# The gate row multiplied ahead of the scatter in a mixture of experts, and the last normalisation split by tile

## The edit

An expert's result is multiplied by the gate row by VectorE as it leaves PSUM, into `y_scaled`; ScalarE's copy and VectorE's subtraction read that instead of PSUM. `y_sum` begins as alpha x instead of zero, so that behind the last scatter it holds the sum that is normalised. The last scatter reports each tile of each half, and a new function adds, measures, normalises and releases tile 0 and tile 1 in an interleaved order; each tile is stored on its own. The second branch, taken only when an expert has more than 128 tokens, is changed to match and is left out of the diff here.

```diff
+    y_scaled = x_rows
+    z_row2 = Carve(y_low_at).take(NT, D)
+    zeros = xu.rearrange("p k n -> p (k n)")
...
-        link(dve.memset(y_sum[:, :, :], 0.0))
-        dve.tensor_copy(scatter, y_sum[:, 0, 0:NT * P])
-        dve.tensor_copy(y_low, y_sum[:, 1, :])
-        dve.tensor_copy(y_part, y_sum[:, 1, :]).then_inc(half_lowered, 2)
+        link(dve.memset(zeros, 0.0))
+        dve.tensor_copy(scatter, zeros[:, 0:NT * P])
+        dve.tensor_copy(y_low, zeros)
+        dve.tensor_copy(y_part, zeros).then_inc(half_lowered, 2)
+        dve.wait_ge(x_ready, NT * 9)
+        dve.tensor_scalar(y_sum[:, :, :], x[:, :, :], ALPHA, None, ALU.mult).then_inc(moe_base, 1)
...
+        dve.wait_ge(moe_base, 1)
+        dve.wait_ge(lnp_landed, lnp_count(9))
...
     def lower_y_dve(dve, e, half):
         cols = slice(half * 512, (half + 1) * 512)
         dve.wait_ge(half_copied, 2 * e + (half + 1))
-        dve.tensor_tensor(y_low[:, cols], acc(0, half), y_part[:, cols], ALU.subtract).then_inc(half_lowered, 1)
+        dve.tensor_tensor(y_low[:, cols], y_scaled[:, cols], y_part[:, cols], ALU.subtract).then_inc(half_lowered, 1)
...
     def last_scatter_pe(pe):
         pe.wait_ge(xg_ready, 2 * (EXPERTS + 1))
         for half in range(2):
-            scatter_pe(pe, EXPERTS, half)
+            pe.wait_ge(half_lowered, 2 * EXPERTS + (half + 1))
+            for t in range(NT):
+                for part in (y_part, y_low):
+                    mm = pe.matmul(bank((6, 4)[half] + t), scatter[:, t * P:(t + 1) * P], part[:, half * 512:(half + 1) * 512],
+                                   start=part is y_part, stop=part is y_low)
+                mm.then_inc(last_scattered, 1)
 
     def expert_act(act, e):
         r = Pass("moe", 1, e)
         ffn_act(act, r)
         for half in range(2):
-            act.wait_ge(*((half_done, e + 1) if half == 0 else (halves_used, r.halves + FFN_HALVES)))
-            act.copy(y_part[:, half * 512:(half + 1) * 512], acc(0, half)).then_inc(half_copied, 1)
+            cols = slice(half * 512, (half + 1) * 512)
+            act.wait_ge(half_scaled, 2 * e + (half + 1))
+            act.copy(y_part[:, cols], y_scaled[:, cols]).then_inc(half_copied, 1)
...
         ffn_dve(dve, step, r)
         for half in range(2):
+            cols = slice(half * 512, (half + 1) * 512)
+            dve.wait_ge(*((half_done, e + 1) if half == 0 else (halves_used, r.halves + FFN_HALVES)))
+            dve.tensor_tensor(y_scaled[:, cols], acc(0, half), lnp[:, 2, cols], ALU.mult).then_inc(half_scaled, 1)
+        for half in range(2):
             lower_y_dve(dve, e, half)
...
+    def last_dve(dve, step):
+
+        def link(ins):
+            ins.then_inc(*step.one())
+            dve.wait_ge(*step.now())
+
+        def added(t, half):
+            part = slice(half * 512, (half + 1) * 512)
+            dve.wait_ge(last_scattered, NT * half + t + 1)
+            link(dve.scalar_tensor_tensor(z[:, t, part], bank((6, 4)[half] + t), late_gate[:, t, EXPERTS:EXPERTS + 1],
+                                          y_sum[:, t, part], ALU.mult, ALU.add))
+
+        def measured(t, half):
+            dve.bn_stats(bn[:, t, half, :], z[:, t, half * 512:(half + 1) * 512]).then_inc(*step.one())
+
+        def spread_of(t):
+            dve.wait_ge(*step.now())
+            dve.bn_aggr(mv[:, t, :], bn[:, t, :, :].rearrange("p a b -> p (a b)")).then_inc(var_ready, 1)
+
+        def center(t):
+            dve.wait_ge(var_ready, NT * 9 + t + 1)
+            dve.scalar_tensor_tensor(z[:, t, :], z[:, t, :], mv[:, t, 0:1], lnp[:, 0, :], ALU.subtract, ALU.mult)\
+               .then_inc(*step.one())
+
+        def scale(t):
+            dve.wait_ge(std_ready, NT * 9 + t + 1)
+            link(dve.reciprocal(rstd[:, t:t + 1], std[:, t:t + 1]))
+            dve.scalar_tensor_tensor(x[:, t, :], z[:, t, :], rstd[:, t:t + 1], lnp[:, 1, :], ALU.mult, ALU.add)\
+               .then_inc(x_ready, 1)
+
+        dve.wait_ge(x_stored, 16)
+        for half in range(2):
+            added(0, half)
+            measured(0, half)
+        spread_of(0)
+        added(1, 0)
+        center(0)
+        measured(1, 0)
+        scale(0)
+        added(1, 1)
+        measured(1, 1)
+        spread_of(1)
+        center(1)
+        scale(1)
...
-        sp.wait_ge(x_ready, NT * LAST_Q)
-        sp.dma_start(out.rearrange("b (t p) d -> p (b t) d", p=P), x[:, :, :]).then_inc(out_stored, 16)
-        sp.wait_ge(out_stored, 16)
+        for t in range(NT):
+            sp.wait_ge(x_ready, NT * 9 + t + 1)
+            sp.dma_start(out[0, t * P:(t + 1) * P, :], x[:, t, :]).then_inc(out_stored, 16)
+        sp.wait_ge(out_stored, 16 * NT)
...
-                else:
-                    ln_dve(dve, step, m, lambda t: y_sum[:, t, :], [(moe_added, EXPERTS + 2)] * NT)
...
-                    for half in range(2):
-                        scattered_dve(dve, EXPERTS, half)
+                    last_dve(dve, step)
```

More of the change, by code:

```diff
@@ L328, in program @@
     moe_added = sem("moe_added")
+    moe_scaled = sem("moe_scaled")
+    half_scaled, last_scattered, moe_base = sem("half_scaled"), sem("last_scattered"), sem("moe_base")
     out_stored = sem("out_stored")
@@ L3177, in moe_add @@
         for t in range(NT):
-            ins = dve.scalar_tensor_tensor(y_sum[:, t, :], acc(t), expert_gate[:, t, bass.ds(e, 1)], y_sum[:, t, :],
-                                           ALU.mult, ALU.add)
+            dve.scalar_tensor_tensor(z_row2[:, t, :], acc(t), expert_gate[:, t, bass.ds(e, 1)], lnp[:, 2, :],
+                                     ALU.mult, ALU.mult).then_inc(moe_scaled, 1)
+            dve.wait_ge(moe_scaled, NT * e + t + 1)
+            ins = dve.tensor_tensor(y_sum[:, t, :], z_row2[:, t, :], y_sum[:, t, :], ALU.add)
         ins.then_inc(moe_added, 1)
         dve.wait_ge(moe_added, e + 2)
+    def last_dve(dve, step):
[35 more added lines that the diff above has]
+        scale(1)
     ACC_READY = {0: (halves_used, FFN_HALVES), 1: (acc_done, 1), 2: (halves_used, 2 * FFN_HALVES),
@@ L3191, in program @@
     SUMS = {"mix": mix_acc, "mls": ml_acc}
-    LAST_Q = max([int(s[2:]) + 1 for s in stages if s.startswith("ln")], default=0)
     def ffn_weights(n):
@@ L3399, in _, with summed @@
                     dve.wait_ge(x_stored, 16)
-                    dve.memset(r_rank, -1.0).then_inc(moe_added, 1)
+                    def summed(t):
+                        dve.tensor_copy(z[:, t, :], y_sum[:, t, :]).then_inc(*step.one())
+                        dve.wait_ge(*step.now())
+                        for i in range(2):
+                            dve.bn_stats(bn[:, t, i, :], z[:, t, i * 512:(i + 1) * 512]).then_inc(*step.one())
+                    ln_dve(dve, step, 9, None, [(moe_added, EXPERTS + 1)] * NT, own=summed)
     @block.tensor
```

## What the kernel has to compute

```python
def layer_norm_2(x, g, b):
    mu = jnp.mean(x, -1, keepdims=True)
    var = jnp.mean(jnp.square(x - mu), -1, keepdims=True)
    return (x - mu) * lax.rsqrt(var + LN_EPS) * g + b

def moe_ffn(u, w_router, w13, w2):            # t is 256 x 1024, float32
    top_val, top_idx = lax.top_k(t @ w_router, 2)
    top_w = jax.nn.softmax(top_val, axis=-1)
    for e in range(8):
        gate_e = jnp.sum(jnp.where(top_idx == e, top_w, 0.0), axis=-1)
        out = out + gate_e[:, None] * swiglu_2(t, w13[e], w2[e])   # 1024 -> 2816 -> 1024
    ...
        u = x * (1.0 + sc_f) + sh_f
        y = moe_ffn(u, ...)
        x = layer_norm_2(DEEPNORM_ALPHA * x + (1.0 + g_f) * y, ln_ffn_g[i], ln_ffn_b[i])
```

## Where the time went without the edit

| what | value |
|---|---|
| time, median of 3 runs | 2485.96 us (2485.52 to 2489.36) |
| the profiled execution: time, span | 2486.94 us, 2485.1 us |
| busy over the span: TensorE (PE), its weight load (PEld) | 2375.3 us (96%), 1950.5 us (78%) |
| busy over the span: VectorE (DVE), ScalarE (ACT) | 1798.5 us (72%), 1273.3 us (51%) |
| stretch 1696 to 2463 us, the experts: PE, DVE, ACT busy | 762.79, 701.80, 572.87 us of 767 |
| stretch 1696 to 2463 us: share of the DMA engines, rate | 0.97, 355 GB/s |
| stretch 2462.5 to 2485.1 us, the end: PE, DVE, ACT busy | 2.93, 17.01, 2.46 us of 22.6 |
| lowering of one piece of weights (L1135, 128 x 2048), mean | 2288 ns |
| clearing of `y_sum` ahead of the routing (L3008, 128 x 2048) | 1765 ns |

### One profiled run, no edit

One profiled execution on the slowest core, in us unless ns is written; L12 is line 12 of the kernel. 1 busy time (PEld: TensorE's weight loads), 2 busy tenths in 40 slices (PEclk: granted clock), 3 DMA queues, 4 the chain that ended last, 5 costly groups with the idle time before them and its releaser, 6 DMA issues.

```text
span 2485.1 us, 32960 instructions
## 1 busy us (share of the span) xinstructions
PE 2375.3 (96%) x12889; PEld 1950.5 (78%) x12889; DVE 1798.5 (72%) x2034; ACT 1273.3 (51%) x1354; POOL 146.6 (6%) x175
## 2 busy tenths in 40 slices
PE   7999999999999999989998997789999999999996
PEld 6878878878878878779846886668888888888885
DVE  5773377857762568859355567768999999989898
ACT  4333344334432444344424435736777777777774
POOL 0000000001000000000010002600000000000000
PEclk9999999999999999999999998889999999999998
DMA  9667348758757268654225553147999999999995
GB/s 328 238 242 169 100 152 279 277 180 272 268 204 172 67 223 283 224 178 158 104 78 178 200 181 111 61 153 257 381 347 361 378 355 355 373 355 360 368 353 201
DMA packets 304844, 591.48 MB, mean 238 GB/s; under 512 B 61583, under 2 KB 97109, under 8 KB 304605
## 3 DMA queue, kind: packets, MB, share of 16 engines
q1 hardware_dynamic: 285954, 521.09, 60.1%
q0 software_dynamic: 18352, 68.70, 8.2%
q10 hardware_dynamic: 428, 0.15, 0.0%
HBM read 587.79 MB, written 2.11 MB: 237 GB/s over the span
## 4 chain that ended last, share of the span: by engine, by line
PE 84%; DVE 8%; ACT 4%; issue 3%; DMA 0%; DVEq 0%; ACTq 0%; SPq 0%
PE psum L904 17%; PE psum L905 17%; PE psum L937 11%; PE psum L1039 6%; PE psum L953 3%; PE psum L1426 3%; PE psum L1433 2%; DVE ring_r L1135 2%; PE psum L2181 2%; PE psum L2914 2%; PE psum L1056 2%; PE psum L897 1%; PE psum L899 1%; PE psum L898 1%; ACT ring_r L1129 1%
## 5 line engine op out<-in xcount | busy, mean ns | idle before, releaser
L1135 DVE TENSOR_TENSOR ring_r<-ring,ring_r 128x2048 fp32r<-128x2048 f32 x286 | 652.5, 2288 | 226.7 <-ACT ring_r L1129 226.4
L1129 ACT CAST ring_r<-ring 128x2048 fp32r<-128x2048 f32 x286 | 546.4, 1912 | 465.1 <-PE psum L937 223.8
L1135 DVE TENSOR_TENSOR ring_r<-ring,tail_r 128x2048 fp32r<-128x2048 f32 x143 | 327.2, 2288 | 83.7 <-ACT tail_r L1129 82.6
L1129 ACT CAST tail_r<-ring 128x2048 fp32r<-128x2048 f32 x143 | 273.3, 1911 | 143.3 <-PE psum L937 77.0
L904 PE MATMUL psum<-ring_r,arena_r 128*128 128x512 f32 (+1 forms) x872 | 337.5, 390 | 4.7 <-issue 4.7
L905 PE MATMUL psum<-ring_r,arena_r 128*128 128x512 f32 (+1 forms) x872 | 332.6, 384 | 0.0
L904 PE MATMUL psum<-ring_r,xT_r 128*128 128x512 f32 (+1 forms) x560 | 209.7, 380 | 0.8 <-ACT pe_col L589 0.8
L905 PE MATMUL psum<-ring_r,z_r 128*128 128x512 f32 (+1 forms) x560 | 207.7, 377 | 0.0
L904 PEld LDWEIGHTS psum<-ring_r,arena_r 128*128 128x128 f32 x872 | 165.0, 189 | 42.5 <-issue 10.9
L905 PEld LDWEIGHTS psum<-ring_r,arena_r 128*128 128x128 f32 x872 | 165.2, 189 | 30.8
L937 PE MATMUL psum<-ring_r,z_r 128*128 128x512 f32 (+1 forms) x840 | 188.9, 369 | 0.0
(11 more groups left out here) (502 smaller groups left out, 3827.8 us busy)
## 6 DMA issues: line engine op xcount, KB each, us to landing
ring<-in_moe_w SPq DMA_DIRECT2D x264, 1024.0 KB, 7.1
arena<-in_ada_w POOLq DMA_DIRECT2D x48, 1024.0 KB, 9.2
ring<-in_ffn_wg SPq DMA_DIRECT2D x44, 1024.0 KB, 7.3
ring<-in_ffn_wu SPq DMA_DIRECT2D x44, 1024.0 KB, 7.5
ring<-in_ffn_wd SPq DMA_DIRECT2D x44, 1024.0 KB, 7.0
ring<-in_ffn_w SPq DMA_DIRECT2D x33, 1024.0 KB, 5.4
ring<-in_mlstm_w_in SPq DMA_DIRECT2D x8, 2048.0 KB, 8.4
ring<-in_mlstm_w_out SPq DMA_DIRECT2D x4, 2048.0 KB, 7.8
```

What stands on the lines that cost most here:

```text
L1129: act.copy(upper[i % UPPERS], place(PN[r.key, i])).then_inc(upper_ready, 1)
L1135: dve.tensor_tensor(low, raw, upper[i % UPPERS], ALU.subtract).then_inc(lower_ready, 1)
```

## Timing with the edit

New time over old: 1.0065, so slower.

The changed kernel takes 2502.72 us (median of 6 runs, 2502.24 to 2505.76) against 2487.33 us for the kernel before in the same comparison; the ratio is 1.0065, 95% interval 1.0055 to 1.0075. It is slower by 15.4 us, and the profiled executions differ as much: spans of 2500.5 and 2485.1 us. In the kernel after, the lines have moved: the lowering of weights is L1140 (before L1135), TensorE's products are L909, L910 and L942 (before L904, L905, L937), the lower part of a hidden chunk (512 columns of an expert's inner layer, which its second layer multiplies) is L1212 (before L1207), the adds of scattered rows L3137 (before L3128).

The account below looks back on a forecast made before the run. TensorE, busy 762.8 of 767 us, was taken to bound the expert loop, and a VectorE chain the last 22 us. With 5 us saved, 0.8 and 5 paid, 2485.96 + 0.8 = 2486.8 us, between 2481 and 2492.5.

Parts of the forecast that it names:

- no change as the likeliest case: Whole kernel: a time within 0.2% of the kernel before, chance 0.63; faster by over 0.2% had 0.15, slower 0.22.
- the end would gain about 5 us: Behind the last expert: two passes per tile go, one multiplication moves ahead, the last store shortens; about 5 us saved.
- the start would cost 0.8 us: Ahead of the routing: VectorE swaps half of a 1.76 us memset for a 2,048-element pass; 0.8 us paid.
- ScalarE's copies and cast would come 2.5 us later: Hand-over between experts: ScalarE waits for both multiplications, so its table load and cast shift by 2.5 us.
- The step that failed: Hand-over: TensorE waits about 0.7 us for a late weight, perhaps 1.2; 5 to 8 us at seven boundaries, 5 taken.
- The first figure: Hand-over: weight lowered near 2374.7 us but wanted by TensorE at 2374.01, a wait of about 0.7 us.
- The forecast's bad case, 2493 us: Loop: VectorE can't catch up within an expert, waits grow, near 2493 us; slower by over 0.2% had chance 0.22.

## Looking back

### Why the prediction was wrong

The forecast was 2486.8 us, within 2481 and 2492.5, with no change as the likeliest case; measured were 2502.7 us, 15.4 us slower than before.

**The main cause.** ScalarE now waits for VectorE before it copies an expert's result, up to 3.0 us, and all that follows comes 2.57 us late. This costs 2.5 us at each of seven hand-overs between experts, 17.6 us, and outweighs the 5.3 us that the new end gains. With the multiplication's work done but ScalarE not waiting for it, the kernel took 2482.5 us; with ScalarE waiting but the multiplication cut to one column, 2498.1 us; with neither, 2481.0 us; with both, 2502.7 us. So 17.2 of the 21.7 us between the last two come with the wait alone, and VectorE's work outside the wait costs nothing that the runs can tell.

**How 2.6 us of ScalarE become 2.5 us of an expert.** Before, ScalarE copied the result from PSUM while VectorE was still busy with two lowerings of 2.29 us. Now the multiplication stands behind these lowerings in VectorE's queue and the copy behind the multiplication. ScalarE then goes from the copies through a table load, two casts, another table load, a silu and a third cast with no gap; at the lowering behind that third cast VectorE begins to work without a gap, and 15 us into this run it makes the lower part of the first hidden chunk (512 columns of the expert's inner layer), for which TensorE waits. Timelines of the last hand-over, before: VectorE's two lowerings, ScalarE's first copy beside them, the start of the run, the hidden chunk and TensorE's wait (the lines of VectorE that are left out of the run have no idle time ahead of them, here and below):

```profile
2362.82 4.49 DVE L1135 TENSOR_TENSOR ring_r<-ring,ring_r 128x2048 fp32r<-128x2048 f32 x2
...
2364.88 0.58 ACT L3161 CAST arena_r<-psum 128x512 fp32r<-128x512 f32 x1
```

```profile
2375.39 2.29 DVE L1135 TENSOR_TENSOR ring_r<-ring,ring_r 128x2048 fp32r<-128x2048 f32 x1 [1.04 <-ACT ring_r L1129]
...
2389.64 0.68 DVE L1207 TENSOR_TENSOR arena_r<-psum,arena_r 128x512 fp32r<-128x512 f32 x1
```

```profile
2390.45 0.49 PE L904 MATMUL psum<-tail_r,arena_r 128*128 128x512 f32 x1 [0.36 <-DVE arena_r L1207]
```

and after, the run with two of VectorE's adds of scattered rows (L3137), and TensorE's wait:

```profile
2396.14 2.29 DVE L1140 TENSOR_TENSOR ring_r<-ring,ring_r 128x2048 fp32r<-128x2048 f32 x1 [1.02 <-ACT ring_r L1134]
2398.35 1.40 DVE L3137 SCALAR_TENSOR_TENSOR arena<-psum,arena 128x512 f32<-128x512 f32 x2
...
2404.66 1.40 DVE L3137 SCALAR_TENSOR_TENSOR arena<-psum,arena 128x512 f32<-128x512 f32 x2
...
2410.38 0.68 DVE L1212 TENSOR_TENSOR arena_r<-psum,arena_r 128x512 fp32r<-128x512 f32 x1
```

```profile
2411.20 0.49 PE L909 MATMUL psum<-tail_r,arena_r 128*128 128x512 f32 x1 [1.68 <-DVE arena_r L1212]
```

The last group of products of the next expert's first piece began at 2365.82 before and 2384.02 after. Counted from there VectorE's run starts 9.57 and 12.12 us later, and TensorE goes on 24.63 and 27.18 us later: 2.55 us each time, as much as ScalarE's copies are late (their end is at 0.79 and 3.36 us). TensorE already waited 0.36 us at this place in the kernel before. So the slack on this path was zero, and the delay at its head is paid in full. When VectorE's adds inside the run were cut from 512 columns to one, with the wait of ScalarE kept, TensorE's wait vanished and the kernel took 2483.1 us; as this also removes the wait that TensorE had before, it shows where the delay is paid and not how much of it.

**Point by point.**

- That the end would gain about 5 us was right: 5.3 us from the last expert's result to the end of the span (23.4 us before, 18.05 after), of which 1.4 us lie behind the issue of the last store, where 1.2 were estimated. With the new start and end but no multiplication the kernel took 6.2 us less than the one before.
- That the start would cost 0.8 us was too much. The clearing of 0.91 us and the alpha pass of 1.22 us replace one clearing of 1.76 us, and the routing starts about 0.1 us later, as TensorE's router products set it (they end at 1672.12 us, VectorE's first step of the routing begins at 1672.17); the 0.8 us by which the kernel after is late ahead of all changed instructions are not this cost. The Trainium skill, in "VectorE: DVE Perf Modes", section on the perf-mode tier table, gives a float32 multiplication by a constant over 2,048 SBUF elements as 1227 ns, twice the rate of one with two tensors; the trace agrees, with 1.22 us against 2.29 us for the lowering.
- That ScalarE's copies and cast would come 2.5 us later was right (2.57 us).
- The step that failed came next. The forecast set the late weight against the product that uses it first, found 0.7 us there, and allowed 1.2 us "where later lowerings are late too". The first figure was right by itself: that product began 0.76 us later, and up to the second scatter of the result TensorE lost 0.9 us. But the delay didn't end there. The lowerings behind it were late by the same 2.55 us, and in the next 17 us TensorE paid the rest, mostly at the hidden chunk. The term was 2.5 us an expert and not 0.7; in seven hand-overs 17.6 us and not 5.
- The forecast's bad case, 2493 us, named the right mechanism (VectorE can't catch up within an expert) but took it for unlikely, and had it 10 us too small. The sign of it was in the trace of the kernel before: TensorE's wait for the hidden chunk stood there in all eight experts.
- A further 1.6 us came from TensorE's clock in one expert and was not forecast at all (below). The interval from the first to the second expert has 0.6 us more than the others, and its cause stays open; with VectorE's work but without ScalarE's wait it has 0.5 us more as well (97.6 us against 97.1), so the wait is not needed for it.

### What to carry to other kernels

Slack is not the distance to the next consumer alone: follow the delayed engine through its gapless run, and the engine that it feeds, to the place where the bottleneck engine already waits, however shortly; a wait of 0.36 us there meant here that the slack was zero. An operation put between a finished result and its reader costs its place in the queue first: here the wait behind two lowerings cost 17 us with hardly any multiplication in it, while 1.2 us of VectorE's work an expert that nobody waited for cost nothing measurable (2482.5 against 2481.0 us), as VectorE was waiting for ScalarE anyway. Here the move shortened an end that runs once and lengthened a hand-over that runs seven times, and the hand-over decided.

### What was not expected of the hardware

In one of the eight experts of the changed kernel TensorE's clock fell behind the wait for the hidden chunk. Busy time by stretch in the kernel after, 4 us behind that wait in the first, the sixth and the eighth expert (columns: stretch, us, busy time of each engine, granted clock, share of the DMA engines, GB/s):

```profile
1711.60:1715.60 4.00, 3.92 (x17) 3.26 (x18) 4.00 (x3) 1.18 (x2) 0.00 (x0) 1.00 1.05 399
2210.40:2214.40 4.00, 3.92 (x10) 3.14 (x11) 4.00 (x3) 0.35 (x1) 0.00 (x0) 0.57 1.05 394
2411.10:2415.10 4.00, 3.90 (x17) 3.27 (x18) 4.00 (x3) 1.22 (x2) 0.00 (x0) 1.00 1.05 394
```

The granted clock was 0.57 instead of 1.00, and 10 products ran in place of 17. They came 0.43 us apart, against 0.23 us at the full level, so that TensorE was at 1.2 and not at 2.4 GHz; this interval has 101.2 us against 99.6. TensorE had waited 1.66 us just before, about as long as in the other experts, where the clock stayed at 1.00. The same fall is in the run in which ScalarE waits but the multiplication is cut to one column, once, in the third expert: 0.82 of the clock from 1906 to 1912 us. The Trainium skill, in "TensorE: Matmul & The Clock Gate", section on HAM oscillation, says that a wait for data can throttle TensorE again, so that the next work starts cold; these rows show it behind one such wait of eight, and the other seven, as long, passed without it.

Each hand-over has a table load of 1.28 us on ScalarE between the copies and the cast, and it stands in the delayed path, before the change as well as after. The Trainium skill, in "ScalarE: Activation LUTs", section on what a table load costs, gives about 1283 ns for the load and about 1380 ns for a drain that goes with it; the trace agrees on the load and shows no drain, as the load starts 0.01 us behind the copies (2386.16 + 1.22, load at 2387.39) and the cast 0.01 us behind the load (at 2388.68).
